# Retention: the squared halves are added before the norm product, and the samples' values ride in the empty rows of the fold product

**Profile.** How to read it: one execution, slowest core, us unless ns; L and a number is a source line. 1 busy time by engine, 2 the same in 40 slices (tenths; PEclk the granted TensorE clock), 3 DMA queues, 4 the chain that set the end, 5 groups by cost and what they waited for, 6 DMA issues and landing times.

```text
span 2683.5 us, 53800 instructions
## 1 busy us (share of the span) xinstructions
PE 2630.4 (98%) x19722; PEld 2596.1 (97%) x19722; DVE 1491.9 (56%) x2387; ACT 1249.6 (47%) x2237; POOL 174.5 (7%) x222
## 2 busy tenths in 40 slices
PE   6999999999999999999999999999999999999997
PEld 6999999999999999999999999999999999999997
DVE  6566665555555555444455666555555555545445
ACT  4455554444444444444444555444444444444443
POOL 5300001000000000000020000110000000000000
PEclk9999999999999999999999999999999999999998
DMA  6655555555555555555555555554555555555554
GB/s 209 202 196 188 186 175 174 160 165 164 162 169 164 157 171 164 160 164 162 163 184 168 192 195 194 186 161 153 171 164 164 164 164 164 164 159 163 164 168 141
DMA packets 429939, 459.02 MB, mean 171 GB/s; under 512 B 19349, under 2 KB 418029, under 8 KB 429872
## 3 DMA queue, kind: packets, MB, share of 16 engines
q1 hardware_dynamic: 407488, 404.38, 49.2%
q0 software_dynamic: 18400, 48.42, 5.3%
q10 hardware_dynamic: 3984, 5.34, 0.6%
HBM read 436.12 MB, written 27.54 MB: 173 GB/s over the span
## 4 chain that ended last, share of the span: by engine, by line
PE 60%; issue 33%; DVE 3%; DVEq 1%; DMA 1%; POOLq 1%; ACT 1%; ACTq 0%; POOL 0%; SPq 0%
PE ps L982 19%; PE ps L984 18%; PE ps L986 18%; DVE w_lo L650 1%; DVE xg_lo L662 1%; DMA new_rs<-st 1%; PE ps L1223 1%; PE ps L1160 1%; PE ps L1232 1%; DVEq L910 1%; DMA raw<-w_in 0%; PE ps L1181 0%; ACT w_hi L363 0%; PE ps L1147 0%; POOLq L1309 0%
## 5 line engine op out<-in xcount | busy, mean ns | idle before, releaser
L650 DVE TENSOR_TENSOR w_lo<-raw,w_hi 128x512 fp32r<-128x512 f32 x1572 | 1067.3, 687 | 910.9 <-ACT w_hi L363 892.6
L363 ACT ACTIVATE w_hi<-raw 128x512 fp32r<-128x512 f32 x1572 | 960.9, 620 | 1105.3 <-PE ps L986 1085.8
L982 PE MATMUL ps<-xg_hi,w_hi 128*128 128x288 f32 x4224 | 1259.2, 298 | 18.7 <-DVE w_lo L650 14.5
L984 PE MATMUL ps<-xg_lo,w_hi 128*128 128x288 f32 x4224 | 1249.2, 296 | 0.0
L986 PE MATMUL ps<-xg_hi,w_lo 128*128 128x288 f32 x4224 | 1248.3, 296 | 0.0
L982 PEld LDWEIGHTS ps<-xg_hi,w_hi 128*128 128x128 f32 x4224 | 795.2, 188 | 25.7 <-DVE w_lo L650 12.6
L984 PEld LDWEIGHTS ps<-xg_lo,w_hi 128*128 128x128 f32 x4224 | 796.5, 189 | 0.5
L986 PEld LDWEIGHTS ps<-xg_hi,w_lo 128*128 128x128 f32 x4224 | 795.6, 188 | 0.0
L982 PE MATMUL ps<-cat_hi,w_hi 128*128 128x288 f32 x1024 | 305.5, 298 | 9.2 <-DVE w_lo L650 8.8
L984 PE MATMUL ps<-cat_lo,w_hi 128*128 128x288 f32 x1024 | 303.2, 296 | 0.0
L986 PE MATMUL ps<-cat_hi,w_lo 128*128 128x288 f32 x1024 | 303.0, 296 | 0.0
(11 more groups left out here) (201 smaller groups left out, 1241.8 us busy)
## 6 DMA issues: line engine op xcount, KB each, us to landing
raw<-w_gate_up SPq DMA_DIRECT2D x352, 512.0 KB, 3.6
raw<-w_in SPq DMA_DIRECT2D x178, 512.0 KB, 3.6
raw<-w_down SPq DMA_DIRECT2D x160, 512.0 KB, 3.7
raw<-w_o SPq DMA_DIRECT2D x64, 512.0 KB, 3.9
st<-state POOLq DMA_DIRECT2D x16, 1024.0 KB, 7.9
new_rs<-st POOLq DMA_DIRECT2D x16, 1024.0 KB, 5.9
raw<-w_down SPq DMA_DIRECT2D x32, 256.0 KB, 2.9
yT<-x_res ACTq DMA_DIRECT2D x4, 576.0 KB, 3.1
```

The costliest lines, as they stand in the source:

```text
L363: nc.scalar.activation(w_hi[q][:, 0:n, :], raw[s][:, n * (j % 2):n * (j % 2) + n, :], ACT.Copy).then_inc(hi_ready[q], 1)
L650: nc.vector.tensor_tensor(w_lo[q][:, 0:n, :], raw[s][:, n * (j % 2):n * (j % 2) + n, :], w_hi[q][:, 0:n, :].bitcast(F32), ALU.subtract).th ...
L982: nc.tensor.matmul(out, w_hi[q][:, t, cols], x_hi[:, x, :], start=(k == 0), stop=False, skip_group_check=True)
L984: nc.tensor.matmul(out, w_hi[q][:, t, cols], x_lo[:, x, :], start=False, stop=False, skip_group_check=True)
```

**Old kernel.**

- profiled execution: 2685.05 us, span 2683.5 us
- TensorE matmul busy: 2630.4 us, 98% of the span, granted clock 0.995
- VectorE, ScalarE, GpSimd busy: 1491.9 us (56%), 1249.6 us (47%), 174.5 us (7%)
- TensorE idle, waits for VectorE's `w_lo`: 23.3 us in 17 waits
- TensorE idle, other waits: 7.9 us (setup), 4.2 us (L999, sum of squares of the residual), 3.8 us (issue)
- one record of L999 on `rot_tmp`: 405 ns mean, 32 records
- one record of L1217, L1215, L1184: 282, 236, 201 ns mean, 32 records each
- one record of L1160 (`state_q`): 382 ns mean, 256 records
- GpSimd add of 128x288 (L1306): 821 ns
- VectorE 32-partition read of PSUM, 256 wide, three operands (L836): 485 ns
- VectorE 128x32 product (L801): 189 ns

**Computes.**

```python
def _retention_chunk(state, q, k, v):
    s = jnp.einsum('bnhd,bmhd->bhnm', q, k) * dmask[None]
    o = jnp.einsum('bhnm,bmhv->bnhv', s, v)
    o = o + jnp.einsum('bnhd,bhdv->bnhv', q, state) * q_decay[None, :, :, None]
    ...
def _mix_out(x, o_swa, o_ret, g_r, w_o):
    o_ret = o_ret * lax.rsqrt(jnp.mean(o_ret * o_ret, axis=-1, keepdims=True) + EPS)
    o_ret = o_ret.reshape(B, T, RET_WIDTH) * jax.nn.silu(g_r.astype(jnp.float32))
    cat = jnp.concatenate([o_swa, o_ret], axis=-1)
    return x + jnp.einsum('btc,cd->btd', cat, w_o)
```

**Patch.** Three things change in each of the eight groups. GpSimd adds the two squared halves, and one product with the ones sums the result over the partitions, instead of two products. The samples' scores are computed in all 128 rows (from `k_copies`, four copies of the samples' keys), VectorE multiplies them with a decay table that is zero in the rows that fold state, and adds the fold table, which is now one only in the strip rows where `state_o` can be nonzero. VectorE also adds the samples' values, masked by a column of ones and zeros, into `state_o`. One product per half then does what two did. ScalarE no longer copies `vr_tok_s`.

```diff
@@ scalar
                     filled(act, "vr_copies", layer, g)
-                    nc.scalar.activation(vr_tok_s[:], bank("vr_copies", PAIR, NS), ACT.Copy)
                     nc.scalar.activation(v_stack[:], bank("vr_copies", PAIR), ACT.Copy).then_inc(v_hi_ready, 1)
@@ vector
                     filled(dve, "ret_s", layer, g)
+                    inner = ret_sT[:, NP + P:]
+                    nc.vector.tensor_tensor(inner, bank("ret_s", NS, P, NP + P),
+                                            table("decay_s")[:, bass.ds(g * NS, NS)], ALU.mult)
                     nc.vector.tensor_tensor(ret_sT[:, 0:NP], bank("ret_s", NP),
                                             table("decay")[:, bass.ds(g * NP, NP)], ALU.mult)
                     nc.vector.tensor_tensor(ret_sT[:, NP:NP + P], bank("ret_s", P, P, NP),
                                             table("decay")[:, bass.ds(g * NP, P)], ALU.mult)
-                    nc.vector.tensor_tensor(ret_sT[0:NS, NP + P:], bank("ret_s", NS, NS, NP + P),
-                                            table("decay_s", NS)[:, bass.ds(g * NS, NS)],
-                                            ALU.mult).then_inc(bank_read[BANK_OF["ret_s"]], 1)
+                    dve.drain()
+                    nc.vector.tensor_tensor(inner, inner, table("fold"),
+                                            ALU.add).then_inc(bank_read[BANK_OF["ret_s"]], 1)
                     split(r + 3, 3, 5)
 
                     dve.wait_ge(v_hi_ready, done + 1)
+                    nc.vector.scalar_tensor_tensor(state_o[:], bank("vr_copies", PAIR), table("v_rows"), state_o[:],
+                                                   ALU.mult, ALU.add).then_inc(o_stacked, 1)
@@ tensor
-                        ins = nc.tensor.matmul(bank("ret_s", NS, NS, NP + P), k_rot[:, d, NP:T], q_rot[:, d, NP:T],
+                        ins = nc.tensor.matmul(bank("ret_s", NS, P, NP + P), k_copies[:, d, :], q_rot[:, d, NP:T],
                                                start=(d == 0), stop=(d == 1))
...
-                    copied(pe, "state_q", layer, g)
-                    pe.wait_ge(v_hi_ready, done + 1)
+                    pe.wait_ge(o_stacked, done + 1)
...
-                        nc.tensor.matmul(bank(name, NS, P, NP), state_o[:, dims], table("fold"), start=False,
-                                         stop=False, skip_group_check=True)
-                        is_filled(nc.tensor.matmul(bank(name, NS, P, NP), vr_tok_s[:, dims],
-                                                   ret_sT[0:NS, NP + P:], start=False, stop=True,
-                                                   skip_group_check=True), name)
+                        is_filled(nc.tensor.matmul(bank(name, NS, P, NP), state_o[:, dims], ret_sT[:, NP + P:],
+                                                   start=False, stop=True, skip_group_check=True), name)
...
-                    pe.wait_ge(o_squared, done + 1)
-                    sum_partitions("gnorm", layer, [rot_tmp[:, v, :] for v in range(2)], g)
+                    pe.wait_ge(o_summed, done + 1)
+                    sum_partitions("gnorm", layer, [rot_tmp[:, 0, :]], g)
@@ gpsimd
+                    pool.wait_ge(o_squared, done + 1)
+                    steady(pool)
+                    nc.gpsimd.tensor_tensor(rot_tmp[:, 0, :], rot_tmp[:, 0, :], rot_tmp[:, 1, :], ALU.add)
+                    pool.drain().then_inc(o_summed, 1)
                     pool.wait_ge(rp_ready, done + 1)
@@ tables
-    put("decay_s", np.concatenate([np.where(same & (n >= 0), gamma[h] ** np.maximum(n, 0), 0.0)
-                                   for h in range(RH)], 1), NS)
-    put("fold", tiled[:, None] == row[None, :])
+    strip = np.arange(P) // NS
+    own_strip = tiled // (2 * DT) == strip
+    v_rows = ((strip == 0) & ~own_strip) | ((strip == 1) & (tiled < 2 * DT))
+    put("fold", own_strip[:, None] & (tiled[:, None] == row[None, :]))
+    put("v_rows", v_rows)
+    n = row[None, :] - tiled[:, None]
+    same = (row[None, :] // DT == tiled[:, None] // DT) & v_rows[:, None]
+    put("decay_s", np.concatenate([np.where(same & (n >= 0), gamma[h] ** np.maximum(n, 0), 0.0)
+                                   for h in range(RH)], 1))
```

More of the change, by code:

```diff
@@ L72 @@
                   ("head_rows", 64), ("cos", T), ("sin", T), ("decay", RH * NP), ("qdecay", RH * NS), ("decay_s", RH * NS),
-                  ("kdecay_s", RH), ("own_rows", DB), ("own", 4 * NS), ("fold", NS)):
+                  ("kdecay_s", RH), ("own_rows", DB), ("own", 4 * NS), ("fold", NS), ("v_rows", 1)):
     TABLES[_name] = (_at, _at + _n)
@@ L181, in hybrid_trunk @@
         vr_tok = over("vr_tok", [P, 2, PAIR])
-        vr_tok_s = over("vr_tok_s", [NS, PAIR])
         k_stack = over("k_stack", [P, PAIR], F32R)
@@ L258, in hybrid_trunk @@
         o_squared = sem("o_squared")
+        o_summed = sem("o_summed")
+        o_stacked = sem("o_stacked")
         cat_hi_ready = sem("cat_hi_ready")
@@ L1466, in shape_tables @@
     put("qdecay", np.concatenate([gamma[h] ** (row % DT + 1.0) for h in range(RH)]))
-    n = row[None, :] - row[:, None]
-    same = row[None, :] // DT == row[:, None] // DT
-    put("decay_s", np.concatenate([np.where(same & (n >= 0), gamma[h] ** np.maximum(n, 0), 0.0)
-                                   for h in range(RH)], 1), NS)
     tiled = np.arange(P) % NS
```

**Forecast.** TensorE, busy for 98% of the span, was taken to set the time. Savings of 6.2 and 3.9 us less 1.6 us added gave 8.5 us net; the forecast was 2673.8 us, 0.31% less, range 2669.5 to 2678.5.

**Effect.** Run time stayed within half a per cent, down by 0.29%.

| | before | after |
|---|---|---|
| median of 9 runs | 2684.67 us (2680.91 to 2687.87) | 2676.74 us (2673.41 to 2678.25) |
| ratio | | 0.9971, 95% interval 0.9960 to 0.9981 |
| span of the profiled run | 2683.5 us | 2671.9 us |
| TensorE matmul busy | 2630.4 us | 2622.2 us |
| VectorE, ScalarE, GpSimd busy | 1491.9, 1249.6, 174.5 us | 1495.8, 1247.4, 181.1 us |

What follows compares the result with a forecast made beforehand.

Steps and rivals of the forecast that it cites:

- the sum: Net TensorE saving over eight groups: 6.2 us from the output halves plus 3.9 from the norm minus 1.6 for scores, 8.5 us.
- The output halves: Output products on TensorE: without the samples' value product two halves take 1.78 us instead of 2.55, saving 6.2 us in all.
- The norm: Norm's sum on TensorE: two fewer records, started 0.245 us apart, save 0.49 us per group, 3.9 us in all.
- The samples' scores with 128 columns of weights: Samples' scores on TensorE: loading 128 weight columns instead of 32 may cost 0.2 us more per group, 1.6 us in all.
- The new waits: TensorE's waits for VectorE's addition (about 0.5 us) before the output products and GpSimd's (0.82 us) before the norm: neither should show.
- the step that failed: Bound on TensorE: none of its listed waits falls on a changed line, so its own work counts one for one.

**Why the prediction was right in its main part, and what it missed.**

The forecast was 2673.8 us from 2682.0, 8.2 us less, with 8.5 us from the sum; measured were 2676.74 us from 2684.67, 7.9 us less (ratio 0.9971, 0.9960 to 0.9981).

**The main cause.** TensorE is busy for 98% of the span and its matmuls start almost without holes, so work removed from it counts one for one as long as no other engine is then late. The samples' value product, put into the empty rows of the fold product (the one that adds up the four strips of queries times state), brings most: with this part alone the kernel took 2676.31 us against 2683.44, and each group was 0.89 us shorter, 7.2 us in eight. Half of that is not the product's work: with the product kept and merely given 128 rows like its neighbours, each group was already 0.45 us shorter and the kernel took 2678.44 us. The other half is the product. The Trainium skill, TensorEngine Tiling (Array Packing), section Key Properties, says that a change of tiling mode drains TensorE. The measurement agrees that the change costs, 0.45 us per group for going from 128 rows to 32 and back twice; that it is a drain is not to be seen in the rows.

**The output halves, predicted at 0.77 us saved per group.** Measured 0.89. The prediction took the cost of a half without the product from where that product started, 0.89 us after the half began, and so 1.78 us for two; they take 1.67. Two readings were off, in opposite directions. The fold product ahead already held a delay of the change of rows: its records took 0.24 us to the next product before and take 0.14 now, 0.10 us more saved in each half. And the slower beginning of the second half was put down to the removed product, but stays almost whole: its first two records start 0.32 us apart before and 0.30 now, against 0.22 in the first half. They start 0.30 apart too where the product is kept with 128 rows, so the change of rows is not the cause; the cause was not tested. The term was 0.12 us too small per group, 1 us in all.

**The norm, predicted at 0.49 us saved per group.** Taken off TensorE's own path: 0.48 or 0.49 us per group (0.40 to 0.48 in the last piece, the rest in the first piece behind it), 3.9 us in all. But half of it was given back at the head of the next group, as told below.

**The samples' scores with 128 columns of weights, predicted at 0.2 us added.** Wrong by nearly all of it: the score products took 1.64 us together before and 1.67 after. The prediction set the narrow records' drawn length, 0.31 us for four, against 0.24 us for two of the fold product, which held the delay of the change of rows. From start to start the four records themselves took 0.24 us before and take 0.37 now, 0.12 more. Against this, 0.21 us passed from the record ahead to the narrow product before, and 0.11 pass now, so that a delay of 0.09 us is gone with the full weights. So 1.6 us of expected cost was 0.2.

**The new waits.** The prediction named two and said that neither would show, and neither does: VectorE's addition of the samples' values into the state copy ends 1.8 us before TensorE needs it, GpSimd's addition of the squared halves 8.5 us before. But it looked only at what the changed instructions wait for, and so missed a wait in code that was not touched. That was the step that failed: it said that none of TensorE's waits falls on a line of the change, and took for granted that TensorE, arriving earlier, finds everything else ready.

From the end of one group to the head of the next a chain runs past TensorE: ScalarE rounds a weight piece, loads a table and takes the norm's root, VectorE inverts it in 1.95 us and multiplies, ScalarE writes the high part, loads a table, stages the next group's queries and rounds the next weight pieces, VectorE subtracts the low part. TensorE meets it twice: at the next group's first scores, which need the staged queries and stand behind six of the eight weight pieces of a round, and at the seventh piece, which needs the low part. The chain's start and these two places, in the kernel before:

```profile
173.85 0.63 ACT L363 ACTIVATE w_hi<-raw 128x512 fp32r<-128x512 f32 x1 [1.43 <-PE ps L986]
...
183.57 0.33 ACT L455 ACTIVATE samp_q<-qT 128x32 f32 x2
...
184.36 0.38 PE L1068 MATMUL ps<-kT,q_head 128*128 128x128 f32 x2
...
184.46 0.69 DVE L650 TENSOR_TENSOR w_lo<-raw,w_hi 128x512 fp32r<-128x512 f32 x1 [1.89 <-ACT w_hi L363]
...
185.37 0.38 PE L982 MATMUL ps<-xg_hi,w_hi 128*128 128x288 f32 x1
```

and in the changed kernel:

```profile
171.94 0.63 ACT L364 ACTIVATE w_hi<-raw 128x512 fp32r<-128x512 f32 x1 [1.43 <-PE ps L991]
...
181.66 0.33 ACT L456 ACTIVATE samp_q<-qT 128x32 f32 x2
...
181.84 0.29 PE L991 MATMUL ps<-xg_hi,w_lo 128*128 128x288 f32 x1
...
182.17 0.48 PE L1073 MATMUL ps<-kT,q_head 128*128 128x128 f32 x2
...
182.54 0.69 DVE L650 TENSOR_TENSOR w_lo<-raw,w_hi 128x512 fp32r<-128x512 f32 x1 [1.89 <-ACT w_hi L364]
...
183.29 0.40 PE L987 MATMUL ps<-xg_hi,w_hi 128*128 128x288 f32 x1
```

From the start of the rounding to the staged queries it took 10.05 us before (173.85 to 183.90) and 10.05 us after (171.94 to 181.99). The norm's product does not lie on it, because ScalarE loads the root's table meanwhile (174.50 to 175.78 before, while the norm's records end at 174.97). So with 0.48 us gone from its own path TensorE arrives first. The queries had been staged 0.46 us before TensorE's first scores; now they are staged 0.18 us before, and the scores start 0.33 us behind the product ahead of them, where 0.13 is usual: a wait of 0.20 us. The pair of records behind the wait costs another 0.10 us. The chain's last part, VectorE's low part of the seventh piece, would have held TensorE as long: it ended at 185.15 in the kernel before and was used from 185.37, 0.22 us later, and in the changed kernel 0.06 us lie between the two (183.23 and 183.29), so there were 0.16 us of room, less than the 0.48 taken. The sixth weight piece with the first scores behind it takes 2.92 us instead of 2.60. That happens in six groups and gives 1.9 us back.

It is shown from both sides. The changed kernel without the reciprocal has the chain 0.32 us shorter and that piece at 2.60 or 2.61 us; the kernel before with the reciprocal issued twice has the chain 2.02 us longer and is 1.84 us slower in each of six groups, 11.0 us over all eight. It also explains why the norm's part alone is worth so little, 2681.14 us against 2683.44 (ratio 0.9992, 0.9982 to 1.0002): of 3.9 us it keeps about 2.

**The sum.** The terms that were too pessimistic (1 us for the halves, 1.4 us for the scores) and the missed loss of 1.9 us nearly cancel. By the traces the groups became 9.3 us shorter, where 8.5 had been forecast. That the sum comes so near is luck in so far as these errors have opposite signs. The medians cannot tell 8.5 from 9.3: what they measure, 7.9 us, has an interval of about 5 to 11 us, and single runs of one kernel differ by 7 us.

**What to carry to other kernels.**

Where one engine is never idle, price work by the time from start to start in its own sequence, and price a matmul of another shape together with the delays before and after it: filling its rows up with zeros was worth half as much here as removing it. After every saving on the busiest engine ask also which chains run past it on other engines without becoming shorter, and how much later than their end the engine arrived before; what is saved ahead of the place where they meet is worth no more than that room until the chain is shortened too. Shortening one step of the chain helps only until another engine's queue comes last: the reciprocal takes 1.95 us, and leaving it out made the chain 0.32 us shorter. When a wait is hidden by reordering, look for the next one that comes out of the same queue.

**What the runs showed of the hardware.**

- TensorE's delay at a change of shape. With all shapes 128 x 128, the first record of the fold product's 32-column stream is followed 0.03 us later by its second and 0.11 us later by the next product. The 32-row product started 0.21 us after the record ahead of it, its own two records were 0.13 us apart, and the product behind it came 0.20 us later.
- A product that waits costs more than its wait. In the changed kernel the first scores of a group started 0.20 us late in six groups, and their pair of records took 0.32 us from start to start against 0.22 without a wait. Since records of TensorE overlap, the profile has its matmuls idle ahead of the first scores for 0.2 us in the whole run, while the weight piece with these scores is 0.31 us longer in each of these groups.
- The granted clock fell in the output stage of the kernel before, after TensorE had waited 4.4 us in three waits for low parts. Columns of the view: stretch, length, busy time of each engine, granted clock, DMA share, GB/s.

```profile
428.00:437.00 9.00, 9.00 (x58) 9.00 (x58) 4.49 (x7) 2.74 (x5) 0.21 (x1) 0.81 0.57 168
420.00:428.00 8.00, 3.91 (x28) 3.63 (x28) 5.12 (x7) 4.16 (x9) 3.28 (x4) 1.00 0.45 145
```

The mean 0.81 is a part of the stretch at 1.2 GHz and the rest at 2.4. In the first stretch in time, 420 to 428, TensorE was busy for 3.91 of 8 us at the full clock; the fall came behind it. In all eight traces the clock falls once in the first output stage, to 1.2 GHz for 3.4 us, and yet that stage takes from 109.7 to 112.1 us; in the second it falls in four of the eight. Against the kernel before the output stages differ by -1.4 to +2.3 us, though no kernel changes anything there. So the clock does not account for the difference in the first stage; its cause was not tested. It is a part of the spread that makes a gain of 2 us invisible in the medians and plain in the starts of the products.
